# Low parts of the weights in the third branch and the output projection: from POOL to DVE, and one placed earlier

## What was changed

Two edits. `lo_on_pool` now gives no unit from `branch_c00` (66) up to the unit before `up00` (89) to POOL; before, eleven of these 24 were POOL's. And DVE's order gets two more `lo_to` calls, one ahead of each `gather_y`. Each takes the list up to four units beyond the first unit of the job that it names, units 40 and 45.

```diff
@@ -110,10 +110,8 @@
     if n < 2:
         return False
-    at = n - UNIT["branch_c10"]
-    if 0 <= at <= UNIT["branch_b11"] - UNIT["branch_c10"]:
-
-        return at == 0 or at % 2 == 1
+    if UNIT["branch_c00"] <= n < UNIT["up00"]:
+        return False
     return n < UNIT["gate_c00"] or n % 3 == 0
@@ -1520,10 +1518,12 @@
             weigh_decays(1)
             lo_to("k1")
             ada_after("k0")
+            lo_to("gate_c1", 1)
             gather_y(0)
             ada_after("gate_c0")
             lo_to("k2")
             ada_after("k1")
+            lo_to("gate_b0", 1)
             gather_y(1)
             ada_after("gate_c1")
             lo_to("gate_b0")
```

## What the kernel has to compute

```
mod = c @ ada_w + ada_b                      # shift, scale, gate for mixing; shift, scale, gate for MLP
h = rms_norm(x) * (1 + scale_mix) + shift_mix
q, k, v, sw_q, sw_k, sw_v, z, xbc, dt, gate_logits = split(h @ w_in)
o_a = differential_attention(q, k, v)        # 4 heads, two softmax maps each
o_b = sliding_window_attention(sw_q, sw_k, sw_v)
o_c = mamba2_ssd(z, xbc, dt)                 # y, gated by silu(z), normalized
merged = g_a * (o_a @ w_a) + g_b * (o_b @ w_b) + g_c * (o_c @ w_c)     # g = sigmoid(gate_logits)
x = x + gate_mix * (merged @ w_out)
h = rms_norm(x) * (1 + scale_mlp) + shift_mlp
x = x + gate_mlp * (relu(h @ w_mlp1) ** 2 @ w_mlp2)
return rms_norm(x) * final_norm_g
```

## Baseline

| | us |
|---|---|
| median of 3 runs | 584.87 (584.12 to 584.97) |
| the profiled execution, its own time | 583.76 |
| its span, from the first to the last instruction of its slowest core | 581.7 |
| spans of the eight cores | 574.8 to 581.7 |
| busy on that core: PE, DVE, ACT, POOL | 510.1, 416.9, 286.7, 197.0 |

### Its profile

One profiled execution on the slowest core, in us unless ns is written; L12 is line 12 of the kernel. 1 busy time (PEld: TensorE's weight loads), 2 busy tenths in 40 slices (PEclk: granted clock), 3 DMA queues, 4 the chain that ended last, 5 costly groups with the idle time before them and its releaser, 6 DMA issues.

```text
span 581.7 us, 7085 instructions; the slowest of 8 cores (574.8 to 581.7 us)
## 1 busy us (share of the span) xinstructions
PE 510.1 (88%) x2738; PEld 416.7 (72%) x2738; DVE 416.9 (72%) x420; ACT 286.7 (49%) x374; POOL 197.0 (34%) x77
## 2 busy tenths in 40 slices
PE   0579959999999999999799999997968778888985
PEld 0457738878889888888588887776856667767764
DVE  3455568868886949937737645477498879999995
ACT  4342432362612115645324567375845577777762
POOL 0000050373642417703112013022563435556562
PEclk9989989999999999999899999998999979999998
DMA  7992174365552543439465026176599858889960
GB/s 238 332 325 97 71 249 171 114 248 181 181 181 109 186 177 109 145 125 286 156 230 184 33 80 226 56 229 220 168 298 347 265 176 273 269 292 326 318 255 36
DMA packets 32145, 115.79 MB, mean 199 GB/s; under 512 B 3568, under 2 KB 4080, under 8 KB 31984
## 3 DMA queue, kind: packets, MB, share of 16 engines
q1 hardware_dynamic: 31104, 111.93, 56.6%
q10 hardware_dynamic: 1008, 3.41, 1.7%
HBM read 114.80 MB, written 0.52 MB: 198 GB/s over the span
## 4 chain that ended last, share of the span: by engine, by line
PE 58%; DVE 25%; DMA 5%; POOL 4%; ACT 3%; issue 3%; SPq 1%; ACTq 0%; DVEq 0%
PE acc L400 21%; PE acc L419 14%; DVE w_lo L1257 10%; PE acc L732 8%; POOL w_lo L367 4%; DMA area<-x_t 2%; DVE ring L1304 2%; PE st L500 2%; ACT w_hi L889 2%; DMA raw<-w_stream 1%; PE st L765 1%; PE st L443 1%; DVE ring L1307 1%; DVE ring L1752 1%; DMA ring<-ada_pieces 1%
## 5 line engine op out<-in xcount | busy, mean ns | idle before, releaser
L367 POOL TENSOR_TENSOR w_lo<-raw,w_hi 128x1024 fp32r<-128x1024 f32 x54 | 143.7, 2672 | 329.7 <-ACT w_hi L889 329.7
L889 ACT ACTIVATE w_hi<-raw 128x1024 fp32r<-128x1024 f32 x100 | 104.5, 1058 | 54.0 <-DMA raw<-w_stream 23.3
L419 PE MATMUL acc<-w_hi,h_hi 128*128 128x512 f32 x256 | 106.2, 415 | 18.0 <-DVE w_lo L1257 10.0
L419 PE MATMUL acc<-w_hi,h_lo 128*128 128x512 f32 x256 | 102.0, 399 | 0.0
L419 PE MATMUL acc<-w_lo,h_hi 128*128 128x512 f32 x256 | 102.0, 398 | 0.0
L1257 DVE TENSOR_TENSOR w_lo<-raw,w_hi 128x1024 fp32r<-128x1024 f32 x46 | 75.3, 1656 | 22.8 <-ACT w_hi L889 22.7
L400 PE MATMUL acc<-h_hi,w_hi 128*128 128x512 f32 (+1 forms) x240 | 78.2, 402 | 14.4 <-DVE area L1376 7.1
L400 PE MATMUL acc<-h_lo,w_hi 128*128 128x512 f32 (+1 forms) x240 | 75.3, 390 | 0.0
L419 PEld LDWEIGHTS acc<-w_hi,h_hi 128*128 128x128 f32 x256 | 49.5, 194 | 35.5 <-issue 17.4
L400 PE MATMUL acc<-h_hi,w_lo 128*128 128x512 f32 (+1 forms) x240 | 74.9, 388 | 0.0
L400 PEld LDWEIGHTS acc<-h_hi,w_hi 128*128 128x128 f32 x240 | 44.5, 194 | 24.2 <-issue 9.3
(11 more groups left out here) (281 smaller groups left out, 752.4 us busy)
## 6 DMA issues: line engine op xcount, KB each, us to landing
raw<-w_stream SPq DMA_DIRECT2D x100, 512.0 KB, 5.2
ring<-ada_pieces SPq DMA_DIRECT2D x32, 512.0 KB, 5.5
area<-w_stream SPq DMA_DIRECT2D x30, 512.0 KB, 6.3
maps<-w_stream SPq DMA_DIRECT2D x16, 512.0 KB, 6.3
area<-x_t SPq DMA_DIRECT2D x8, 512.0 KB, 9.6
ring<-mix_pieces SPq DMA_DIRECT2D x8, 512.0 KB, 13.6
swb<-w_stream SPq DMA_DIRECT2D x8, 512.0 KB, 6.8
raw<-mix_pieces SPq DMA_DIRECT2D x4, 512.0 KB, 13.9
```

The source lines that it names most:

```text
L367: pool.tensor_tensor(w_lo[:, n % SPLIT], raw_unit(n), w_hi[:, n % SPLIT].bitcast(F32), ALU.subtract).then_inc(S["lo_pool"], 1)
L419: mm = pe.matmul(result(name)[:, 0:HALF], tile_of(x, k), wt[:, n % SPLIT, w], start=i == 0 and kk == 0 and t == 0, stop=n == units[-1] and ...
L889: act.activation(w_hi[:, n % SPLIT], raw_unit(n), ACT.Copy).then_inc(S["hi_ready"], 1)
```

## Timing with the edit

Change in run time: -1.6%.

The changed kernel takes 576.59 us in the median of its five runs against 584.87, 8.3 us less. Two of the five, at 591.97 and 620.54, fell into a slower state that other kernels here show too, so the ratio, 0.9838 (95% interval 0.981 to 0.9867), rests on the other three: 573.81, 576.12 and 576.59. By the ratio the gain is 9.5 us, with an interval of 7.8 to 11.1. The forecast was 574.9, a gain of 10.0.

What follows compares the result with a forecast made beforehand. The kernel was taken to run at PE's pace except where PE waits for DVE. Core 0 sets the time: 5.3 (k2) + 4.7 (branch stage) = 10.0, so 584.87 - 10.0 = 574.9 us; range about 569.5 to 580.

Steps and rivals of the forecast that it cites:

- k2's low part: Before k2: made earlier, it removes PE's 3.8 us wait and the slow clock behind; 6.6 on core 3, 5.3 on core 0.
- The branch stage: Branch stage to the first unit of up: eleven low parts moved to DVE gain 7.0 on core 3, 4.7 on core 0.
- The step up to L1696: Low half of the merged rows, at 444.99 on core 3: 10.6 refunded less 6.8 added, so 3.8 us earlier.
- rival (d): Branch stage: DVE becomes the bound without refund, seven low parts cost 8.0, time 587.6 us; chance 0.05.
- The refund: Branch stage: with POOL silent, DVE's seven stretched operations get back 10.6 us, bounded by nothing and 10.6.
- (b): Only k2's gain arrives; in the branch stage the order of low parts and gatings eats the refund; 579.6 us; chance 0.13.
- The four low parts 86 to 89: Behind the merged rows: made in a row on DVE, 6.6 us with 89 beside POOL's unit 90, against 7.7 before.
- The wait before the turn: Before the turn of the merged rows (L828): PE's wait of 3.5 us shrinks to under 1.
- The slack claim: Branch stage: PE's new waits, about 0.5 and 2.3 us, cost only PE's slack, since DVE sets the end.
- the one from core 0 to the time: Last step of the sum: core 0, gaining 10.0 against core 3's 13.6, ends last and sets the time.
- The MLP stage: Carried over unchanged: core 3 limited by PE at clock 0.81, core 0 by DVE, busy for 87.43 of 90 us.
- the fit at 420.15: Branch stage: a stretched DVE operation, 420.15 to 422.39, matched POOL's low part, 419.98 to 422.37; basis for the 10.6 refund.

Runs made afterwards that it cites:

- pool_cut: The kernel before, with POOL's eleven low parts of units 66 to 89 cut from 1024 columns to 8; branch and out took 49.78 us against 61.95.
- pool_beside: The changed kernel, with POOL making a same-size subtraction on an unread buffer for each of the eleven units; branch and out took 68.84 us against 56.64.
- gate_first: The changed kernel, with the gating of branch_b0 ahead of low parts 77 and 78 instead of behind them; ratio 0.9802 to the kernel before.
- end_dve: The changed kernel, with DVE making all low parts from branch_c0 to the end, MLP stage included; 560.69 us, ratio 0.9591 to the kernel before.
- branch_only: The kernel before, with only the eleven low parts moved from POOL to DVE; ratio 0.9918, 5.5 us less.

## Looking back

### Why the prediction was right, and where it was not

**k2's low part: right, in mechanism and size.** It is made right behind ACT's high part, k2 follows without a wait, and its pace is k1's (10.88 for 11.13). Forecast 6.6 on core 3 and 5.3 on core 0; measured in the stage 26.64 - 19.82 = 6.8 and 25.35 - 19.82 = 5.5. The clock's share came back as forecast: 0.57 around the start of k2 before, 1.00 now. The delay of `gather_y(0)` cost nothing: all eight cores take the same 19.82. The first unit of up came 9.4 us earlier on core 3 (459.63 for 469.08), not 10 to 14, for the late start below.

**The branch stage: right in sum.** Forecast 7.0 on core 3 and 4.7 on core 0; measured 63.29 - 56.69 = 6.6 and 60.88 - 56.54 = 4.3. The step up to L1696 was to be 3.8 earlier: from the start of the k2 stage to L1696 it was 444.99 - 273.7 = 171.3 and is 438.51 - 277.7 = 160.8, 10.5 less, of which 6.8 are k2's: 3.7. Behind it 2.9 came of the 3.2 forecast. Price and refund were not measured up to L1696 alone. The seven added low parts on the path were priced at 8.0 (rival (d)); `pool_cut` gives at least 6.9 for branch and out together. The refund was set at 10.6 for the branch stage on one fit of two ends to 0.2 us, which is little evidence for seven operations; `pool_beside` brings back 44.74 - 35.00 = 9.7 in that stage, and 12.2 with out. Rival (d), no refund, falls with that, though its 25% of the chain was core 0's, and 15% core 3's. So does (b): PE's waits of 0.5 and 2.3 came as forecast (0.5 before 421.58, 2.28 for L1626), and `gate_first` shows that the longer one was slack; the shorter was not tried by itself. The four low parts 86 to 89 were to take 6.6 with the last beside POOL's unit 90, and took 6.82 (444.06).

**What was missed inside it.** The wait before the turn did go (0.4). But PE stops again at the next place, 1.8 for L1696, where it stood 0.7 on core 0 before and under 0.5 on core 3. The slack claim holds for the waits themselves, yet a drop of the clock behind one cost three cores 1 us each, which no term had.

**The sum: 1.7 us too low by the medians**, 576.59 for 574.9. By the ratio the gain is 9.5, 0.5 short of the 10.0. The forecast lies among the three executions that the ratio rests on, 573.81 to 576.59, so no miss is shown there. But one step did not hold in the profiled execution, the one from core 0 to the time. Core 0 set the end before, and the sum took that it would go on doing so. In the changed kernel's profiled execution it came to the k2 stage at 269.5, first of all cores, and won another 4.2 in the stage up to `da_attend(1)` (105.19 to 100.98), so it ended at 561.4. Core 3 won 6.8 + 6.6 = 13.4 in the touched stages, as forecast (13.6), but reached the first of them 4.0 later and spent 1.8 more in the MLP stage, whose first 10 us had a granted clock of 0.60 instead of 0.83: 13.4 - 4.0 - 1.8 = 7.6, and 581.7 - 7.6 = 574.1. Core 7, as late as core 3, reached them 2.3 later and won only 61.95 - 59.15 = 2.8 in branch and out, where it lost 1.0 and 1.5 against the other cores. The start is untouched by the change and lies 5 to 9 us apart on the cores of an execution, so which core ends last is drawn anew. That 10.0 came so near, with core 0 no longer last, is in part luck.

**The MLP stage: the number right, the reading wrong.** It was carried over, and it took 114.66 for 115.81. But the prediction read DVE's 87.43 of 90 us as the limit of a full DVE. It was the same standing behind POOL as in the branch stage, and had the fit at 420.15 been asked there too, the larger gain, 11.8 us, might have been seen.

### What to carry to other kernels

Before work is taken off an engine that looks full, ask whether its busy time is work: lay its long operations beside the same operations elsewhere, and their ends beside those of the engine with which it may share something. Here eleven subtractions moved onto the busy DVE made it less busy, 22 more took 11.8 us off the MLP stage, more than the whole change gave, and where PE set the pace the same move gave nothing. And where the slowest of several cores is the metric, forecast a stage's saving for each core and expect the core that ends last to change.

### What the runs showed that was not expected

An operation of DVE on 128x4 numbers, 0.15 to 0.17 us by itself, can take 2.24 to 2.26 us, nearly the length of POOL's subtraction beside it (2.33 to 2.39), and two such in a row each stood so. And a granted clock of 0.81 over 480 to 540 us shows in the traces of two kernels, on cores 2 to 5 before and on cores 2 and 3 after. Two cores of the changed kernel in that stretch, 0 and 3 in this order:

```profile
480.00:540.00 60.00, 53.92 (x241) 42.85 (x240) 58.59 (x38) 43.36 (x46) 36.96 (x13) 1.00 0.95 316
...
480.00:540.00 60.00, 60.00 (x244) 50.14 (x243) 51.51 (x38) 44.69 (x49) 33.44 (x12) 0.81 0.92 300
```

At 0.81 PE fills the stretch and the stage takes 115.6 to 117.4 us, not much over the 114.1 to 116.0 of the cores that wait for DVE at 1.00. In none of the ten other kernels' profiled executions did a core show it there, not even in `end_dve`, where PE is busy for 60 of 60 us at 1.00 on all eight. Executions without a trace list mean clocks as low as those cores have (0.935 to 0.944) or nearly so, and don't show in which stretch: 0.948 and 0.943 on cores 0 and 1 of `branch_only` at 582.80, 0.940 and 0.943 on cores 4 and 5 of the kernel before at 584.44. Wherever a list has a mean of 0.952 or less, a whole pair of neighbours has it: 0 and 1, 2 and 3, 4 and 5, or 6 and 7. What brings it on stays open. The Trainium skill (TensorE: Matmul & The Clock Gate, Part 1) tells of a limiter at 13/16 that takes a whole die. The level agrees, but here cores 0 and 1 of the same die kept 1.00.
